# Another order for the first half's steps, and the first feed-forward tile's h made in the mixer's last step

## What was changed

The early steps take gate sums and gate rows ahead of the transposes and of KV0, ScalarE squares and DVE's scaling of the next h move forward, and each early step loads and casts two weight pieces instead of three; the 14 pieces left over are cast in steps 15 (six) and 16 (eight). The first x is loaded ahead of the constants, and gpost only in step 16. In step N the first four 128-row blocks of the feed-forward's input are loaded back, squared, scaled, transposed and put into `h2T_near`, which lies in the mixer's gate weights; the feed-forward begins with its matmuls, and makes h2T itself from tile 1 on. Two of the near row pairs of the second feed-forward weight move to a tile of their own (`NEAR_O` from 8 to 6).

```diff
--- before.py
+++ after.py
...
             if early(t):
-                order = [("CUM", G), ("KV0", True), ("P2", G), ("KV1", True), ("CV2", True), ("P3", G), ("CV3", True),
+                order = [("CUM", G), ("P2", G), ("KV0", True), ("KV1", True), ("CV2", True), ("P3", G), ("CV3", True),
                          ("MV0", True), ("PD0", G), ("MV1", True), ("PD1", G)]
...
         Wr_flat = Wr[:].rearrange("p k c -> p (k c)")
-        NEAR, NEAR_O, EARLY_O = 4, 8, 5
+        NEAR, NEAR_O, EARLY_O = 4, 6, 5
         near_pairs = [Wr_flat[:, q * 4096:(q + 1) * 4096].rearrange("p (k c) -> p k c", k=8) for q in range(NEAR)]
         near_rows = Wg[:].rearrange("p k c -> p (k c)").rearrange("p (j n) -> p j n", n=D)
+        h2T_near = Wg[:].rearrange("p k c -> p (k c)")[:, 2 * NEAR_O * D:2 * NEAR_O * D + 8 * T2].rearrange("p (k t) -> p k t", k=8)
+        NS = T2 // 128
         NW = 8
...
                     return range(0, n_first)
-                lo = min(len(pieces), n_first + 3 * t)
-                return range(lo, min(len(pieces), lo + 3)) if t < NT1 else range(0)
+                if t < NT1 - 1:
+                    return range(n_first + 2 * t, n_first + 2 * t + 2)
+                lo = n_first + 2 * (NT1 - 1)
+                return range(lo, lo + 6) if t == NT1 - 1 else range(lo + 6, len(pieces)) if t == NT1 else range(0)
...
                     e.dma_start(out=stg_view(i), in_=pieces[i][1]).then_inc(stg_in[i % NSTG], 16)
+                def load_head(g):
+                    e.wait_ge(h_done, N * CPT)
+                    e.wait_ge(x_out[g % 2], 16 * (g // 2 + 1))
+                    if g >= 2:
+                        e.wait_ge(head_done, g - 1)
+                    e.dma_start(out=x_sb[g % 2][:], in_=out[g * 128:(g + 1) * 128, :]).then_inc(x_in[g % 2], 16)
...
+                for c in range(CPT):
+                    load_x(0, c)
                 for dst, src in consts:
                     e.dma_start(out=dst[:], in_=src).then_inc(const_in, 16)
-                e.dma_start(out=gpost[:], in_=gains_d[:, 1, :]).then_inc(const_in, 16)
-                for c in range(CPT):
-                    load_x(0, c)
                 for t in STEPS:
...
                                 e.wait_ge(x_out[c], 16 * k)
+                            else:
+                                e.wait_ge(w_cast, len(pieces))
                             r0 = (k * CPT + c) * 128
                             e.dma_start(out=xr[c][:], in_=xm[r0:r0 + 128, :]).then_inc(xr_in1[c], 16)
+                    if t == NT1:
+                        e.dma_start(out=gpost[:], in_=gains_d[:, 1, :]).then_inc(gpost_in, 16)
+                    if t == N:
+                        e.wait_ge(q_add, CPT * NT1)
+                        e.dma_start(out=scrq[:].rearrange("p a b -> p (a b)"), in_=gains_d[:, 2, :]).then_inc(gpre_in, 16)
+                        for g in range(NS):
+                            load_head(g)
                     for i in pieces_of(t):
...
                         if G:
+                            gate_sums(t)
                             k_transposes(t)
                         h_transposes(t, 0)
                         if G:
-                            gate_sums(t)
+                            gate_rows(t)
                         h_transposes(t, 1)
                         kv_block(t, 0)
-                        if G:
-                            gate_rows(t)
                         kv_block(t, 1)
...
                         x_block(t, 7)
+                    if t == N:
+                        head_transposes(0)
+                        head_transposes(1)
+                    if M:
                         y_block(t, 6)
...
                         out_block(t, 0, 0)
+                    if t == N:
+                        head_transposes(2)
+                    if M:
                         out_block(t, 0, 1)
+                    if t == N:
+                        head_transposes(3)
                     if S:
...
                     e.activation(out=to, in_=x_sb[c][:], func=AF.Square, accum_out=xst[:, col:col + 1]).then_inc(ssq, 1)
+                def head_square(g):
+                    e.wait_ge(x_in[g % 2], 16 * (N + 1 + g // 2))
+                    if g:
+                        e.wait_ge(ssq, N * CPT + g)
+                    e.activation(out=mqkT[:].rearrange("p a b -> p (a b)"), in_=x_sb[g % 2][:], func=AF.Square, accum_out=xst[:, g:g + 1]).then_inc(ssq, 1)
+                def head_evict(g):
+                    T, fr = pt_of("FH%d" % g, N)
+                    b, n = ring_at("X7", N)
+                    e.wait_ge(rfull1[b], n + 1)
+                    copy3(h2T_near[:, :, g * 128:(g + 1) * 128], T[:, 0:1024]).then_inc(fr, 1)
...
                     if early(t):
+                        ahead = [2] if t < 0 else x_loads(t)
                         evict_h(t, 0)
                         evict_h(t, 1)
                         if t < 0:
                             square_x(1, 0)
                             square_x(1, 1)
-                        evict_v(t, 1)
                         if G:
                             row_exp(t)
+                        evict_v(t, 1)
                         conv_first(t, 2)
                         if G:
                             weights_exp(t)
+                        log_f(t)
                         conv_first(t, 3)
+                        for n in ahead:
+                            square_x(n, 0)
                         conv_tanh(t, 2)
                         conv_tanh(t, 3)
                         evict_mv(t, 0)
-                        log_f(t)
                         evict_mv(t, 1)
-                        if t < 0:
-                            square_x(2, 0)
-                            square_x(2, 1)
-                        else:
-                            for n in x_loads(t):
-                                square_x(n, 0)
-                                square_x(n, 1)
+                        for n in ahead:
+                            square_x(n, 1)
                         continue
...
                     TS(out=h_sb[c][:], in0=x_sb[c][:], scalar1=xst[:, col:col + 1], scalar2=None, op0=ALU.mult).then_inc(h_done, 1)
+                def head_make(g):
+                    e.wait_ge(rstd, N * CPT + g + 1)
+                    e.wait_ge(gpre_in, 16)
+                    b, k = pt_at("A%d" % g, N - 2) if g < 2 else pt_at("FH%d" % (g - 2), N)
+                    e.wait_ge(tfull1[b], k + 1)
+                    STT(out=h_sb[g % 2][:], in0=x_sb[g % 2][:], scalar=xst[:, g:g + 1], in1=scrq[:].rearrange("p a b -> p (a b)"),
+                        op0=ALU.mult, op1=ALU.mult).then_inc(head_done, 1)
...
                             k_evict(t)
-                        kv_take(t, 0)
+                        for n in h_of(t):
+                            h_make(n, 0)
                         if G:
                             row_max(t)
-                        kv_take(t, 1)
                         for i in todo[0:1]:
                             cast(i)
                         if G:
                             row_decay(t)
-                        conv(t, 2)
+                        kv_take(t, 0)
+                        for n in h_of(t):
+                            h_make(n, 1)
                         if G:
                             spread(t)
-                        for n in h_of(t):
-                            h_make(n, 0)
+                        kv_take(t, 1)
                         if G:
                             weigh(t)
+                        conv(t, 2)
                         conv(t, 3)
-                        for n in h_of(t):
-                            h_make(n, 1)
-                        for i in todo[1:3]:
+                        if G:
+                            state(t, 0)
+                        for i in todo[1:2]:
                             cast(i)
                         mqk(t, 2)
-                        if G:
-                            state(t, 0)
                         mqk(t, 3)
...
             junk2 = Wr_flat[:, NEAR * 4096 + D:NEAR * 4096 + 2 * D]
-            h2T = [sb2("h2T%d" % i, [128, 8, T2], BF16) for i in range(2)]
+            h2T = [h2T_near, sb2("h2T", [128, 8, T2], BF16)]
             actT = sb2("actT", [128, NJB, T2], BF16)
...
                     pn += 2
-                    head(c)
                 for ti in range(NT2):
...
-                e.wait_ge(const2_in, 32)
-                for c in range(NS):
-                    head(c)
                 for ti in range(NT2):
                     hb = h2T[ti % 2]
-                    e.wait_ge(tfree, (ti + 1) * NS)
+                    if ti:
+                        e.wait_ge(tfree, ti * NS)
                     for jb in range(NJB):
...
```

More of the change, by code:

```diff
@@ L139, in pt_order @@
                      ("AO0", t, S), ("AO1", t, S), ("MT0", t, S), ("MT1", t, S), ("QT0", t, P)]
+            if t == N:
+                return [("FH%d" % g, t) for g in range(4)]
```

(100 more changed lines are left out.)

## The program it belongs to

```python
def reference(x, ..., w_in, w_attn_branch, w_mlstm_branch, w_out, w_ffn_in, w_ffn_out):   # x [4, 8192, 1024]
    proj = rmsnorm(x, norm_pre_mix) @ w_in                       # 4360 columns
    aq, ak, av, mq, mk, mv, mo, mi, mf, gates = split(proj)
    attn_out = sliding_window_attention(rope(aq), rope(ak), av, sinks)      # window of 128 tokens
    mq, mk = split(silu(causal_depthwise_conv(concat(mq, mk))))
    cell = head_rmsnorm(mlstm_chunkwise(mq, mk, mv, mi + b_i, mf + b_f))    # a state carried from chunk to chunk of 128 tokens
    mlstm_out = sigmoid(mo) * cell
    merged = g_attn * (attn_out @ w_attn_branch) + g_mlstm * (mlstm_out @ w_mlstm_branch)   # g: sigmoid(gates)
    x = x + rmsnorm(merged @ w_out, norm_post_mix)
    gate, up = split(rmsnorm(x, norm_pre_ffn) @ w_ffn_in)         # 2 x 2816 columns
    return x + rmsnorm((silu(gate) * up) @ w_ffn_out, norm_post_ffn)
```

## Baseline

| what | value |
|---|---|
| time of an undisturbed run | 2249.99 us |
| profiled execution, its own time | 2250.0 us |
| its span on the slowest core (cores: 2234.5 to 2248.5) | 2248.5 us |
| PE busy | 2046.3 us (91%) |
| DVE, ACT, POOL busy | 1099.1, 995.0, 685.0 us |
| mean granted TensorE clock | 0.949 |
| window 112 to 281 us (early steps): PE busy, granted clock, DMA | 127.11 of 169 us, 0.73, 152 GB/s |
| window 400 to 600 us (whole steps): PE busy, granted clock | 196.44 of 200 us, 1.00 |
| window 1260 to 1300 us: PE busy, granted clock | 12.07 of 40 us, 0.62 |

### One profiled run, no edit

One profiled execution on the slowest core, in us unless ns is written; L12 is line 12 of the kernel. 1 busy time (PEld: TensorE's weight loads), 2 busy tenths in 40 slices (PEclk: granted clock), 3 DMA queues, 4 the chain that ended last, 5 costly groups with the idle time before them and its releaser, 6 DMA issues. The chain is left out here.

```text
span 2248.5 us, 45467 instructions; the slowest of 8 cores (2234.5 to 2248.5 us)
## 1 busy us (share of the span) xinstructions
PE 2046.3 (91%) x13793; PEld 1213.7 (54%) x13793; DVE 1099.1 (49%) x2723; ACT 995.0 (44%) x2291; POOL 685.0 (30%) x1138
## 2 busy tenths in 40 slices
PE   2677777999999999999998579999999999999998
PEld 1444445777777777777775334444444444444443
DVE  3666657878777777777776122222212121212121
ACT  3556646666666666666665122222212121213111
POOL 1222223444444444444445330202020202020202
PEclk9776777999999999999999779999999999999999
DMA  5444421011111111111117594202020202020101
GB/s 159 141 141 151 165 74 40 30 59 59 59 59 59 59 59 59 59 59 59 59 36 118 136 179 79 103 10 103 10 103 10 94 19 94 19 87 27 67 9 57
DMA packets 77532, 167.10 MB, mean 74 GB/s; under 512 B 8048, under 2 KB 36336, under 8 KB 77168
## 3 DMA queue, kind: packets, MB, share of 16 engines
q1 hardware_dynamic: 51424, 146.88, 19.9%
q0 software_dynamic: 25872, 17.30, 5.8%
HBM read 147.91 MB, written 33.55 MB: 81 GB/s over the span
## 5 line engine op out<-in xcount | busy, mean ns | idle before, releaser
L1810 PE MATMUL RG<-h2T,Wfi 128*128 128x512 bf16 x1792 | 391.5, 379 | 0.0
L1930 DVE TENSOR_TENSOR actT<-sg,RG 128x512 bf16<-128x512 bf16 x176 | 121.0, 687 | 451.2 <-PE RG L1810 418.7
L434 PE MATMUL RB<-Wr,hT 128*128 128x512 bf16 (+2 forms) x1536 | 297.5, 341 | 27.1 <-ACT hT L767 13.6
L1810 PEld LDWEIGHTS RG<-h2T,Wfi 128*128 128x128 bf16 x1792 | 174.5, 98 | 206.5
L1893 ACT ACTIVATE sg<-RG 128x512 bf16<-128x512 f32 x176 | 104.3, 596 | 369.8 <-PE RG L1810 369.8
L434 PE MATMUL RB<-hT,Wg 128*128 128x256 bf16 x2048 | 243.9, 274 | 3.5 <-DVE rr L1462 3.2
L1859 PE MATMUL RG<-Wg,actT 128*128 128x512 bf16 x1024 | 231.5, 379 | 0.0
L1810 PE MATMUL RG<-h2T,Wr 128*128 128x512 bf16 x1024 | 225.7, 382 | 1.4 <-ACT h2T L1876 1.4
L434 PEld LDWEIGHTS RB<-Wr,hT 128*128 128x128 bf16 x1536 | 137.7, 102 | 158.1 <-issue 53.2
L434 PEld LDWEIGHTS RB<-hT,Wg 128*128 128x128 bf16 x2048 | 193.3, 98 | 39.7 <-issue 16.7
L1941 DVE SCALAR_TENSOR_TENSOR r<-RG,yst,gains 128x512 f32<-128x512 f32 x64 | 45.1, 747 | 283.3 <-POOL yst L1774 283.3
(11 more groups left out here) (185 smaller groups left out, 3480.4 us busy)
## 6 DMA issues: line engine op xcount, KB each, us to landing
out<-xr SPq DMA_DIRECT2D x64, 512.0 KB, 2.7
x_sb<-xp SPq DMA_DIRECT2D x32, 512.0 KB, 4.7
x_sb<-xm SPq DMA_DIRECT2D x32, 512.0 KB, 3.8
xr<-xm SPq DMA_DIRECT2D x32, 512.0 KB, 4.5
xh<-out SPq DMA_DIRECT2D x32, 512.0 KB, 5.3
xr<-out SPq DMA_DIRECT2D x32, 512.0 KB, 3.9
xr<-w_in SPq DMA_DIRECT2D x18, 512.0 KB, 7.2
Wfi<-w_fi POOLq DMA_DIRECT2D x14, 512.0 KB, 15.5
```

The source lines that it names most:

```text
L434: ins = e.matmul(out_ap, lhsT=l, rhs=r, start=(i == 0), stop=(i == n - 1))
L1810: ins = e.matmul(RING[u % NR], lhsT=l, rhs=r, start=(i == 0), stop=(i == n - 1))
L1930: e.tensor_tensor(out=actT[:, jb, :], in0=sg[jb % 2][:], in1=RING[u % NR], op=ALU.mult).then_inc(rfree[u % NR], 1)
```

## A guess before measuring

PE was taken as not the only bound: early steps by ScalarE's work between MV and CV2, the seam by PE's late feed-forward start. 2250 - 30 + 7 - 2 - 21 = 2204 us, 2200 with a slightly better clock; range 2165 to 2236.

## On the chip

Change in run time: -3.5%.

The changed kernel took 2170.72 and 2172.40 us where the kernel before took 2249.99 and 2251.55 us: a ratio of 0.9648, with a 95% interval of 0.9607 to 0.9690, so 79 us or 3.5% faster.

The account below looks back on a forecast made before the run.

Parts of the forecast that it names:

- 2 us off each early step: Early steps: ScalarE work moved ahead of MV and earlier gate rows save 2 us on each of 15 steps, 30 us.
- part of 1 us: Early steps: gate rows taken before hT is ready spare part of PE's 1 us wait for the gates' maxima.
- a slightly better clock: Early steps: a slightly better PE clock takes the forecast from 2204 to 2200 us.
- The third weight piece: One cast less per early step saves nothing on the path; 14 casts moved to steps 15 and 16 cost some 7 us.
- The start: Program start: loading the first x ahead of the constants, without gpost, may give 2 us.
- The seam: Step N to feed-forward: 30.25 us before PE begins goes, less 4 us step N growth and 5 us weight wait; 21 left.
- The way to a slower kernel: No early-step gain, 30 us in steps 15 and 16, whole seam given back: 2280 us; slower by over 2%: 0.03.

## Afterwards

### Why the prediction was half right

- **Faster, and how much.** The kernel was forecast at 2200 us (2165 to 2236) and took 2171.6 us where it took 2250.8 before. The direction was right, the time lies near the low end of the range, and the gain of 50 us was too small by 29.
- **Main cause: the early steps' new order, on PE, ScalarE and DVE together.** With that order alone put back on the three engines, and all else of the change kept, the kernel took 2230.7 us and the early steps (14 intervals) 240.2 us, against 2171.6 and 186.9 with it and 2250.9 and 244.3 before.
- **The step that failed: 2 us off each early step.** It was 4.1 us in the median over the cores (57.4 us in 14 intervals, not 30 in 15 steps), and most of it did not come from where the prediction sought it. The prediction took the stretch from the second block of values (MV) to the next convolution block (CV2) for the bottleneck, and had 1.8 us of it go when ScalarE's logarithm and one square moved forward. That stretch fell by 1.2 us, from 7.36 to 6.12 (medians over the cores); with the logarithm and the squares alone put back, a step took 0.8 us longer. The larger part came in the stretch from CV2's start to MV's end: 7.05 us where it had been 10.17. The prediction had counted only "part of 1 us" for it and left its matmuls at their old lengths. PE stood idle there for 1.42 us a step, 1.30 of it for the chain over the gates' maxima, and now for 0.06: that chain's small matmuls now come ahead of the last copy of hT (the transposed h), so the chain runs while PE waits for hT, before CV2. PE's busy time there fell as well, from 8.67 to 6.93 us for the same matmuls.
- **The clock was kept out of the sum.** Beyond "a slightly better clock" the prediction took matmul times as given. PE was idle for 4.4 us of a step before and 2.5 after, and busy for 13.0 and 10.7 us with the same matmuls (medians over the cores); on core 0, between 113 and 230 us, the mean granted clock was 0.70 and 0.84. So about half of the gain appears as waits that went and half as matmuls at a higher clock. That is a division of time and not of causes: no run held the waits and changed the clock alone, and in the kernel before core 0 and core 3 took the same 240 us for the 14 intervals at mean clocks of 0.72 and 0.76. The Trainium skill, TensorE: Matmul & The Clock Gate, Part 1, says that PE's clock is at half rate by default and goes to the full one by how busy PE has lately been; the rows agree as to the two levels, eight CV2 matmuls at 1.89 or 1.05 us. The total of idle time doesn't order the kernels: with three weight pieces a step in the new order the clock was 0.91 to 0.93 with 26 to 28 us of 117 idle, and before the change 0.71 and 0.72 on cores with as much. Where PE's breaks lie does better, though no run tests it alone: in the four kernels with 0.8 to 1.5 us idle a step between CV2 and MV's end (the one before, and those with the old order put back on all three engines, on PE or on DVE) PE was busy there for 7.8 to 9.2 us, in the four with at most 0.3 us idle for 6.5 to 7.1.
- **The engines' orders need one another.** With PE's order alone put back the early steps lost 40 us; with DVE's alone they lost 68 us, more than with all three put back together (53 us). A move that shortens one engine's path can set up a new wait if the engine that feeds it isn't moved too.
- **The third weight piece: nearly off the path, as forecast.** With three pieces a step again, the early steps took 5.5 us longer and steps 14 to 17 gave 6.2 us back. For the casts moved into those steps the forecast was 7 us, and the whole change measured 7.9.
- **The start: 7.8 us instead of 2.** Half of it went with the old order put back (4.0 us). The other half stayed in that run, and the fewer pieces aren't it (with three pieces step 0's mark stayed at 45.7 us). What is left is the loads' order, read from the traces but not put back in a run: on core 5 the wait for the constants ended at 16.5 us with gpost (a gain vector) behind them, and at 12.2 us with x ahead and gpost gone.
- **The seam: the net right, by two errors that cancel.** Forecast were 26 us less up to the feed-forward's first matmul and 5 us given back while it waits for weights; measured, 20.0 us less and 1.5 us more, so 18.5 net for 21. The 30 us before the first matmul did go (from step N's last matmul to it 9.5 us, before 40.5). But step N, the mixer's last, grew by 11.2 us and not by the 4 forecast, since ScalarE stood still in it for rows that had not landed (8.55 us on core 0), and PE for 9.25 us behind it; with the squares moved behind the rows' arrival, step N took 39.5 us in place of 49.0, and the way from its start to the feed-forward 6.2 us less.
- **The way to a slower kernel** that the prediction named, a dear stretch in steps 15 and 16 and the seam's gain given back to the wait for weights, did not come: steps 14 to 17 took 7.9 us more, and PE waited 3.0 us for weights on core 0, 1.4 in the median.

### What to carry to other kernels

In a loop that is not full, don't price a reorder by one path with its durations fixed: split the loop where PE's long blocks begin and end, see which small chain stands between those blocks, and count that the blocks themselves may get shorter when they run with fewer breaks (here PE's busy time from CV2 to MV's end went from 8.7 to 6.9 us a step). Put the chain of small dependent operations where PE must wait anyway, and move the orders of all engines that feed it together. Where work is slipped into another stage's idle time, the place in each engine's order has to come after its data's arrival: here a wait of 8.55 us for DMA in the middle of ScalarE's order held PE for 9.25 us behind it.

### What the runs showed of the hardware that was not expected

- The mean granted clock of the early steps (core 0, 113 to 230 us) ranged from 0.70 to 0.93 for nearly the same PE work, and did not follow the total of idle time: 0.70 with 23.6 us of 117 idle before, 0.93 with 28.1 us idle in the new order with three weight pieces loaded and cast a step.
- Neighbouring steps of the changed kernel run the same block at different levels: CV2 in 1.05 us at 182.00 and in 1.89 us at 195.13. On core 0 the stretch from CV2's start to MV's end alternates from step to step between some 6.2 and 9.1 us through most of the early steps.
